# A hybrid decoder step: the gated heads' decayed keys kept as a triangle

### What does this kernel compute?

```python
def gla(q, k, v, log_a, S0):
    ...
    mask = jnp.tril(jnp.ones((L, L), dtype=bool))[None, None, :, :, None]
    def step(S, inp):
        qc, kc, vc, ac = inp
        b = jnp.cumsum(ac, axis=2)
        rel = jnp.where(mask, b[:, :, :, None, :] - b[:, :, None, :, :], -jnp.inf)
        s = jnp.einsum('bhic,bhjc,bhijc->bhij', qc, kc, jnp.exp(rel))
        o = jnp.einsum('bhij,bhjv->bhiv', s, vc) + jnp.einsum('bhic,bhcv->bhiv', qc * jnp.exp(b), S)
        ...
```

### What was edited?

`KG` keeps, for query block i, only the first 32(i+1) keys: 32 + 64 + 96 + 128 = 320 columns a head pair in place of 512. The operations on DVE run over blocks with all three pairs in one (four of 3 x 32(i+1) elements) and no longer over pairs (three of 4 x 128). The stationary operand of a score matmul is 32, 64, 96 or 128 columns wide, and its output has as many partitions. The mask, before one operation of 6 x 128 elements, becomes three memsets of the part above the triangle and four multiplications, one for each block.

```diff
-        KG = place("KG", [128, 3, 4, 128], r_kk)
+        KG = place("KG", [128, 3, 320], r_kk)
+        def sub_keys(i):
+            return slice(16 * i * (i + 1), 16 * (i + 1) * (i + 2))
...
-                                mm(both[:, :, w], KG[:, p, i, :], QE[:, s % 2, p, :, w], True, True)
+                                mm(both[0:32 * i + 32, :, w], KG[:, p, sub_keys(i)], QE[:, s % 2, p, :, w], True, True)
...
-                        do(KG[:, :, :, :], KG[:, :, :, :], ACT.Exp, scale=1.0 / 16).then_inc(pre_exp.sem, 1)
+                        do(KG[:, :, :], KG[:, :, :], ACT.Exp, scale=1.0 / 16).then_inc(pre_exp.sem, 1)
...
-                        for p in range(3):
-                            last = tt(KG[:, p, :, :], spread(gref[:, p, c, :], [128, 4, CH], 2),
-                                      spread(GB[:, p, CH * c:CH * c + CH], [128, 4, CH], 1), ALU.subtract)
-                            if p < 2:
+                        for i in range(4):
+                            w = 32 * i + 32
+                            last = tt(KG[:, :, sub_keys(i)], spread(gref[:, :, c, i], [128, 3, w], 2),
+                                      GB[:, :, CH * c:CH * c + w], ALU.subtract)
+                            if i < 3:
...
-                        for p in range(3):
-                            last = stt(KG[:, p, :, :], KG[:, p, :, :], CAP, spread(KT[:, 3 + p, t0:t0 + L],
-                                                                                  [128, 4, CH], 1), ALU.min, ALU.mult)
-                            if p < 2:
+                        for i in range(4):
+                            w = 32 * i + 32
+                            last = stt(KG[:, :, sub_keys(i)], KG[:, :, sub_keys(i)], CAP, KT[:, 3:6, t0:t0 + w],
+                                       ALU.min, ALU.mult)
+                            if i < 3:
...
-                    if c < NC:
+                    if c < NC and grp == 1:
+                        V_.memset(sm[32:64, :, 0:32], 0.0).then_inc(dve_step.sem, dve_step.tick())
+                        V_.memset(sm[64:128, :, 0:64], 0.0).then_inc(dve_step.sem, dve_step.tick())
+                        V_.memset(sm[96:128, :, 64:96], 0.0).then_inc(dve_step.sem, dve_step.tick())
+                        for i in range(4):
+                            r, w = slice(0, 32 * i + 32), slice(32 * i, 32 * i + 32)
+                            last = tt(sm[r, :, w], ps[r, :, w], m[r, :, w], ALU.mult)
+                            if i < 3:
+                                last.then_inc(dve_step.sem, dve_step.tick())
+                    elif c < NC:
                         last = tt(sm, ps, m, ALU.mult)
```

### What did one profiled run look like?

One profiled execution on the slowest core, in us unless ns is written; L12 is line 12 of the kernel. 1 busy time (PEld: TensorE's weight loads), 2 busy tenths in 40 slices (PEclk: granted clock), 3 DMA queues, 4 the chain that ended last, 5 costly groups with the idle time before them and its releaser, 6 DMA issues. The chain is left out here.

```text
span 2038.4 us, 32604 instructions
## 1 busy us (share of the span) xinstructions
PE 1961.9 (96%) x14294; PEld 1826.7 (90%) x14294; DVE 891.6 (44%) x1270; ACT 595.9 (29%) x835; POOL 648.6 (32%) x311
## 2 busy tenths in 40 slices
PE   7999999899999999999999999999989999999996
PEld 7998786797699999999999978769968999999996
DVE  5537677543353320332336467773442533113324
ACT  4114622232342221222321255222332422122221
POOL 3333012332043333333433320123312433333341
PEclk9999899999999999999999998999999999999998
DMA  6332323735222222222244222256351222222221
GB/s 238 119 103 75 98 74 104 256 128 210 88 76 83 84 83 94 83 84 83 83 175 133 84 86 83 82 172 238 139 192 43 82 83 83 86 91 83 83 83 68
DMA packets 67988, 224.99 MB, mean 110 GB/s; under 512 B 13524, under 2 KB 16248, under 8 KB 66312
## 3 DMA queue, kind: packets, MB, share of 16 engines
q1 hardware_dynamic: 67848, 222.91, 31.9%
HBM read 202.96 MB, written 16.38 MB: 108 GB/s over the span
## 5 line engine op out<-in xcount | busy, mean ns | idle before, releaser
L1137 POOL TENSOR_TENSOR WL<-RAW,WH 128x1024 fp32r<-128x1024 f32 (+1 forms) x244 | 600.2, 2460 | 1078.1 <-ACT WH L1164 1078.1
L642 PE MATMUL PS<-XH,WH 128*128 128x288 f32 x2880 | 623.5, 298 | 19.5 <-POOL WL L1137 17.8
L642 PE MATMUL PS<-XH,WL 128*128 128x288 f32 x2880 | 619.5, 297 | 0.0
L642 PE MATMUL PS<-XL,WH 128*128 128x288 f32 x2880 | 618.9, 297 | 0.0
L1164 ACT ACTIVATE WH<-RAW 128x1024 fp32r<-128x1024 f32 x244 | 259.0, 1061 | 1011.6 <-PE PS L642 978.6
L642 PEld LDWEIGHTS PS<-XH,WH 128*128 128x128 f32 x2880 | 467.1, 190 | 25.0 <-POOL WL L1137 20.4
L642 PEld LDWEIGHTS PS<-XL,WH 128*128 128x128 f32 x2880 | 467.0, 190 | 0.0
L642 PEld LDWEIGHTS PS<-XH,WL 128*128 128x128 f32 x2880 | 466.8, 190 | 0.0
L642 PE MATMUL PS<-HH,WH 128*128 128x288 f32 x704 | 151.2, 296 | 3.6 <-DVE FT L2179 3.6
L642 PE MATMUL PS<-HL,WH 128*128 128x288 f32 x704 | 150.7, 296 | 0.0
L642 PE MATMUL PS<-HH,WL 128*128 128x288 f32 x704 | 150.6, 296 | 0.0
(11 more groups left out here) (252 smaller groups left out, 2055.6 us busy)
## 6 DMA issues: line engine op xcount, KB each, us to landing
RAW<-in_w_gu SPq DMA_DIRECT2D x88, 512.0 KB, 3.2
RAW<-in_w_dn SPq DMA_DIRECT2D x48, 512.0 KB, 3.2
RAW<-in_w_in SPq DMA_DIRECT2D x44, 512.0 KB, 3.6
KV<-in_cache_k SPq DMA_DIRECT2D x32, 512.0 KB, 7.9
KV<-in_cache_v SPq DMA_DIRECT2D x32, 512.0 KB, 5.6
MW<-in_w_xk SPq DMA_DIRECT2D x16, 512.0 KB, 4.6
RAW<-in_w_v SPq DMA_DIRECT2D x16, 512.0 KB, 3.2
RAW<-in_w_out SPq DMA_DIRECT2D x16, 512.0 KB, 7.2
```

Of the source, the lines that this page charges most:

```text
L642: return nc.tensor.matmul(out, lhsT=lhsT, rhs=rhs, start=start, stop=stop)
L1137: nc.gpsimd.tensor_tensor(WL[:, s, w], RAW[:, r, w], WH[:, s, w].bitcast(f32), ALU.subtract).then_inc(split_done.sem, 1)
```

### How fast was the old version?

| | before |
|---|---|
| median of 3 runs | 2045.27 us (2044.33 to 2049.74) |
| the profiled execution, time / span | 2040.22 / 2038.4 us |
| granted TensorE clock, mean | 0.986 |
| PE, DVE, ACT, POOL busy | 96%, 44%, 29%, 32% |
| first gated scores of layer 0, last of layer 1 | 252.9 us, 1332.0 us |

### What was expected?

The prediction took TensorE to bound the chunk steps: eight gated steps saving 0.8 us each make 6.4 us, of which it counted 5.5. It forecast 2039.5 us, between 2034.5 and 2047.

### Did it help?

Run time went up by 0.69%.

| | before | changed |
|---|---|---|
| median, us (20 executions each) | 2043.56 (2031.49 to 2050.97) | 2055.66 (2043.05 to 2069.95) |
| ratio, with its 95% interval | | 1.0069 (1.0049 to 1.0088) |
| profiled execution, span in us | 2038.4 | 2043.6 |
| granted clock, mean over the span | 0.986 in the profile; median 0.983 over 29 executions beside the first experiments | 0.984 in the profile; median 0.977 over the 20 |

The change makes the kernel slower by 0.69%, about 12 us. The changed kernel's executions lie 27 us apart and follow their clock: the fastest, 2043.05 us, had a mean granted clock of 0.985, the slowest, 2069.95 us, one of 0.969. That is 1.7 us for each 0.001 between these two; a straight line through all 20 gives 1.6. The profiled execution is one of the quickest, so 5 of the 12 us stand in its trace, and the page shows nearly the same busy times as before.

What follows compares the result with a forecast made beforehand.

Steps and rivals of the forecast that it cites:

- What bounds the chunk steps: Chunk steps, 252 to 372 us: TensorE sets the pace and hardly waits for DVE before the sample's steps.
- DVE: Gated steps: two key passes 1.2 us less together; mask from 0.95 to about 2.1 us, within 2.70 us idle.
- The score matmuls: Gated steps: narrower loads are shorter and still overlap at width changes; 1.8 us a step in place of 2.6.
- a saving of 6.4 us: Score matmuls of eight gated steps: 0.8 us less each, of which 5.5 us in all reach the end.
- The rival that the prediction named: Gated steps: 24 width changes each drain TensorE 0.1 us, some 1.6 us more a step, near 2058 us; slower had chance 0.15.
- The sum: Whole kernel: 8 x 0.8 = 6.4 us less from the gated steps' score matmuls, 5.5 counted as reaching the end.

Runs made afterwards that it cites:

- the first experiments: Narrow score matmuls alone in the kernel before, ratio 1.0059; the changed kernel with 128-column score matmuls, 0.9990; the changed kernel with rows ordered by block, 1.0033.

### Why was the prediction wrong?

It forecast 2039.5 us, 5.8 us under the 2045.27 us that it started from; measured were 2055.66 us, 12.1 us over the 2043.56 us of the kernel before.

**What bounds the chunk steps: right.** It held that TensorE sets their pace. From 252 to 345 us, where the four gated steps of layer 0 lie, TensorE waits for nothing before or after the change.

**DVE: right, and of no weight.** It forecast 1.3 us for each pass over the keys, a mask of 2.1 us, and that the longer mask would fall into idle time. Measured were 1.36 us, 2.15 us, and 3.14 us of idle time ahead of the mask. With the score matmuls alone put back to 128 columns, all of this stayed, and the kernel took 0.9990 of the time before (0.9966 to 1.0013).

**The score matmuls: the step that failed first.** It held that narrow loads still overlap where the width changes, read from one place where three loads of 64 columns were followed by three of 128. That was a change to the full width, and such a change is free in the changed kernel too: where 96 columns are followed by 128, nothing is lost. The others are not free. In the change the width goes 32, 64, 96, 128 and back for each head pair, eleven changes in the 24 rows of a gated step. A change from 32 to 64 or from 64 to 96 columns costs 0.14 us, one from 128 back to 32 costs 0.12, and over all eleven it is 0.10 us each. The forecast was 1.8 us a step in place of 2.6; measured were 2.97, and 0.09 us more at the entry, where the first narrow load follows wide ones. With the same matmuls ordered by width, three changes in place of eleven, the 24 rows took 2.17 us. The cost by width was sized right: 0.056, 0.058, 0.085 and 0.112 us a row against 0.055, 0.055, 0.082 and 0.109 forecast. So a saving of 6.4 us became a loss of 0.44 us in each of eight steps, 3.5 us.

The Trainium skill, "TensorE: Matmul & The Clock Gate", section "LDWEIGHTS (loading the stationary operand)", says that a load's time goes with its columns, and puts it at the columns divided by 1.2, in ns. By that figure loads of 64, 96 and 128 columns take an estimated 53, 80 and 107 ns. The trace agrees in the pace within a width, where rows start 58, 85 and 112 ns apart; rows of 32 columns, at 56 ns, are hardly faster than those of 64. The loads themselves last 108, 134, 161 and 192 ns, of which some 80 do not shrink with the width.

The rival that the prediction named, a drain of 0.1 us at every change of width, was the right mechanism at about the right price. Its count was wrong: it took 24 changes a step, as many as there are rows, where there are eleven and the one at the entry. So 1.6 us a step were feared and 0.44 came. That its 2058 us are near the measured time is chance, since most of the loss has another cause.

**The main cause of the measured time, not thought of: TensorE's clock.** The sum took the clock as given. The changed kernel's median clock was 0.977; that of the kernel before was 0.983 in the runs that list it. At 1.7 us for each 0.001, from the changed kernel's fastest and slowest execution, the difference of 0.006 is about 10 us, an estimate. With the 3.5 us of the scores that is somewhat more than the 12.1 us measured. At a like clock nearly all of the loss is gone: the changed kernel's five executions between 0.981 and 0.985 had a median of 2045.0 us, 21 such executions of the kernel before 2045.6 us. Five executions are too few to show the 3.5 us of the scores. The low clock does not lie in the gated steps, whose stretch stands at 1.00 in all traces. It lies in the sample's steps behind them, each layer's last three chunk steps for the 64 decode tokens, where TensorE has small matmuls and waits for DVE. In one execution of the changed kernel 30 us stood at 0.50 there, and 12 matmul rows that take 2.74 us at full clock took 5.33. The Trainium skill, "TensorE: Matmul & The Clock Gate", section "What's actually happening", knows two levels of the clock; these rows show 0.50 and 1.00.

Narrow operands are not needed to lower it. The kernel before with six wide score matmuls more in each layer, which only make the gated steps longer, fell to 0.9785 and was 0.44% slower, where the added matmuls alone would cost 0.13%. Nor do narrow operands always bring it: the changed kernel with nine wide ones more in each layer stood at 0.981. The changed kernel with its matmuls ordered by width, whose gated steps are shorter than before, had 0.9775 and was 0.33% slower. Common to the kernels with a low clock is that the sample's steps came 1.2 to 1.7 us later or 1.5 us earlier in the layer than before. Where they moved by less than 0.5 us, the clock was 0.982.

So a later start of those steps is shown to lower the clock with nothing narrow. For an earlier start it rests on one kernel that has the narrow matmuls too. Whether narrowness adds something of its own, 0.977 against 0.9785, is not shown. Why one shift costs the clock and another does not was not shown either. The shift does not settle a single execution: with the narrow matmuls alone put into the kernel before, which shifts the steps by the same 1.68 us as the whole change, one trace had the clock at 1.00 in layer 0's sample's steps. Each kernel's low stretches are known from one or two traces, and the other executions only by their mean clock.

### What carries over to other kernels?

Put matmuls with narrow stationary operands of one width together: here the scores of a gated step then took 2.17 us, and going through the widths in turn 2.97, against 2.62 at full width. When an overlap is read from one place in a trace, ask whether that place is of the same kind: here the change to 128 columns that was read costs nothing, and the other changes cost 0.12 to 0.14 us. Where a kernel has a sparse stretch on TensorE, compare the granted clock of many executions before an effect of half a per cent is put down to the instructions that were changed. A change that moves the beginning of such a stretch by as little as 1.5 us can cost more than the instructions it saves.

### What was not expected of the hardware?

- A change of the stationary operand's width cost TensorE about 0.10 us on average: 24 rows took 2.97 us with eleven changes and 2.17 us with three. Changes from 32 to 64 and from 64 to 96 columns cost 0.14 us, from 128 to 32 0.12 us, from 96 to 128 nothing. The Trainium skill, "TensorE: Matmul & The Clock Gate", section "Step-by-step: what each phase is for", tells that a load may be drawn ahead of running matmuls; with alternating widths these runs show less of that: in one gated step idle times of 0.2 and 0.3 us stand before the loads of 96 and 64 columns, and none before those of 128.
- The mean granted clock of one and the same program on one core differed from execution to execution, 0.969 to 0.985 for the changed kernel, and its time with it by 27 us.
- The clock's median followed a shift of the sample's steps: 0.982 to 0.983 with less than 0.5 us, 0.977 to 0.9785 at 1.2 to 1.7 us, 0.981 (six executions) at 3.6 us.
